# A mixture of experts with its first round outside the loop over rounds, the count of rounds made later, and other numbers of unread matmuls

**Trace summary.** How to read it: one execution, slowest core, us unless ns; L and a number is a source line. 1 busy time by engine, 2 the same in 40 slices (tenths; PEclk the granted TensorE clock), 3 DMA queues, 4 the chain that set the end, 5 groups by cost and what they waited for, 6 DMA issues and landing times.

```text
span 566.4 us, 7341 instructions
## 1 busy us (share of the span) xinstructions
PE 541.1 (96%) x2827; PEld 357.7 (63%) x2827; DVE 286.3 (51%) x498; ACT 196.1 (35%) x331; POOL 48.7 (9%) x55
## 2 busy tenths in 40 slices
PE   7999999999999998999999997999999999999991
PEld 4899789799777887545433435976687545433430
DVE  2677767648638567322221128699767322222127
ACT  3563343444435445212111114357634212111112
POOL 0300000000000001070000044000001070000001
PEclk9999999999999998999999999899998999999997
DMA  8999544545435573599999999991350599999921
GB/s 292 407 414 399 181 138 164 184 148 159 164 124 190 181 277 141 203 393 425 421 426 422 426 422 237 277 374 58 117 181 1 190 393 425 421 426 424 426 118 74
DMA packets 23171, 153.53 MB, mean 271 GB/s; under 512 B 2960, under 2 KB 3248, under 8 KB 5216
## 3 DMA queue, kind: packets, MB, share of 16 engines
q1 hardware_dynamic: 21520, 145.10, 67.5%
q0 software_dynamic: 1040, 6.26, 2.9%
q10 hardware_dynamic: 576, 1.70, 1.0%
HBM read 152.00 MB, written 1.05 MB: 270 GB/s over the span
## 4 chain that ended last, share of the span: by engine, by line
PE 87%; DVE 6%; ACT 2%; issue 2%; DMA 1%; DVEq 0%; SPq 0%; ACTq 0%
PE ps L751 20%; PE ps L594 14%; PE ps L773 10%; PE ps L536 8%; PE ps L822 5%; PE ps L921 5%; PE ps L784 5%; PE ps L660 4%; PE ps L671 3%; PE ps L1005 2%; PE ps L568 2%; DMA ring_low<-in_w_ret_in 1%; PE ps L721 1%; PE ps L761 1%; DVE z L1786 1%
## 5 line engine op out<-in xcount | busy, mean ns | idle before, releaser
L1381 DVE TENSOR_TENSOR ret_parts<-ring_low,ret_parts 128x1024 fp32r<-128x1024 f32 x61 | 74.6, 1224 | 64.7 <-ACT ret_parts L1110 64.5
L751 PE MATMUL ps<-ring_low,moe_work 128*64 128x512 f32 x400 | 100.2, 594 | 0.0
L1110 ACT ACTIVATE ret_parts<-ring_low 128x1024 fp32r<-128x1024 f32 x61 | 64.6, 1059 | 95.6 <-PE ps L594 50.6
L594 PE MATMUL ps<-ret_parts 128*128 128x512 f32 x336 | 78.8, 394 | 0.0
L594 PEld LDWEIGHTS ps<-ret_parts 128*128 128x128 f32 x336 | 62.9, 188 | 14.0 <-issue 1.0
L751 PEld LDWEIGHTS ps<-ring_low,moe_work 128*64 128x64 f32 x400 | 31.1, 137 | 54.0 <-issue 53.3
L1268 ACT ACTIVATE moe_parts<-ps 128x512 fp32r<-128x512 f32 x32 | 19.1, 597 | 122.1 <-PE ps L773 122.1
L1758 DVE TENSOR_TENSOR moe_parts<-ps,moe_parts 128x512 fp32r<-128x512 f32 x32 | 22.1, 692 | 75.5 <-ACT moe_parts L1268 75.5
L536 PE MATMUL ps<-ret_parts 128*128 128x256 f32 x384 | 46.7, 283 | 0.0
L536 PEld LDWEIGHTS ps<-ret_parts 128*128 128x128 f32 x384 | 46.3, 192 | 0.1
L773 PE MATMUL ps<-ring_low,moe_work 128*64 128x512 f32 x176 | 43.8, 598 | 0.0
(11 more groups left out here) (218 smaller groups left out, 635.6 us busy)
## 6 DMA issues: line engine op xcount, KB each, us to landing
ring_low<-in_w_moe_in SPq DMA_DIRECT2D x50, 1024.0 KB, 10.3
ring_low<-in_w_ret_in SPq DMA_DIRECT2D x22, 1024.0 KB, 11.6
ring_low<-in_w_moe_out SPq DMA_DIRECT2D x22, 1024.0 KB, 11.4
ring_high<-in_w_moe_in SPq DMA_DIRECT2D x14, 1024.0 KB, 10.5
ring_high<-in_w_moe_out SPq DMA_DIRECT2D x10, 1024.0 KB, 9.4
ring_low<-in_w_ret_out SPq DMA_DIRECT2D x8, 1024.0 KB, 4.9
ln_rows<-in_ln_rows POOLq DMA_DIRECT2D x4, 1024.0 KB, 12.5
ring_low<-in_w_swa_in SPq DMA_DIRECT2D x3, 1024.0 KB, 16.6
```

The costliest lines, as they stand in the source:

```text
L594: last = mm(ps[:, vg_bank(h, j, t), :], xT_parts[:, a, 2 * i + k, t * P:(t + 1) * P], w[:, b, k, :], start=(i == 0 and k == 0 and n == 0), ...
L751: last = mm(ps[e * SLOTS:(e + 1) * SLOTS, 4 + i % 2, :], xsT[:, half * KT // 2 + k, (2 * i + e) * SLOTS:(2 * i + e + 1) * SLOTS], w[e][:, ...
L1110: af(w_parts[:, p % SPLIT_BUFS, 0, :], ring_low[:, u % RET_RING, p % 2 * PIECE:(p % 2 + 1) * PIECE], ACT.Copy).then_inc(w_high, 1)
L1381: tt(w_parts[:, b, 1, :], ring_low[:, u % RET_RING, p % 2 * PIECE:(p % 2 + 1) * PIECE], w_parts[:, b, 0, :].bitcast(F32), ALU.subtract).th ...
```

**Old kernel.**

| what | value |
|---|---|
| median of three runs | 566.22 us |
| the profiled execution | 568.29 us, span 566.4 us |
| mean granted TensorE clock | 0.981 of full speed |
| TensorE matmul busy | 541.1 us (96%), 2827 instructions |
| VectorE busy | 286.3 us (51%), 498 instructions |
| ScalarE busy | 196.1 us (35%), 331 instructions |
| share of the chain that ended last | PE 87%, DVE 6%, ACT 2%, issue 2%, DMA 1% |
| TensorE's waits, 218 to 350 us | 1.2 us for `chosen`, 1.0 us for the one-hot matrix, 0.3 us for a scatter's input |
| TensorE's waits, 432 to 566 us | 0.8 us for the one-hot matrix, 0.3 us for a scatter's input, 0.2 us for a gather's copy |
| 220 to 226 us | clock 0.72, TensorE busy 5.59 us |
| 434 to 439 us | clock 1.00, TensorE busy 4.71 us |

**Computes.**

```python
def hier_moe(x, w_group, b_group, w_router, b_router, w_in, w_out):
    t = x.reshape(B * S, D)                       # 256 x 1024
    group_logits = t @ w_group + b_group          # 4 groups, the best one is kept
    g_gate = softmax(group_logits)[best group]
    sel_logits = (t @ w_router + b_router)[best group]   # 4 experts of that group
    top_val, top_idx = lax.top_k(sel_logits, 2)
    expert_w = one_hot(top_idx) * softmax(top_val)
    combine = one_hot(best group) * g_gate * expert_w
    for gi in range(4):
        h = jnp.einsum('td,edf->tef', t, w_in[gi])
        a, u = jnp.split(h, 2, axis=-1)
        act = jax.nn.silu(a) * u * combine[:, gi, :, None]
        out = out + jnp.einsum('tef,efd->td', act, w_out[gi])
    return out
x = layer_norm(DEEPNORM_ALPHA * x + ffn, ln_gain[i, 1], ln_bias[i, 1])
```

**Change tried.** The first round is emitted outside the loop on TensorE, ScalarE and VectorE; the loop over further rounds stands behind a branch that is taken over it when there is one round. The number of rounds is computed on VectorE behind the copies of the first gather and the rest of the one-hot matrix, and the weights of the slots with it. TensorE reads the number behind its first round, the other two in the middle of theirs. The one-hot matrix of a next round is no longer made in the middle of each round. The unread matmuls ahead of the ranks are 20 in the first mixture and 12 in the second (12 in both before), those behind them 9 (10 before).

```diff
@@ TensorE
                 pe.wait_ge(tri_ready, 1)
-                keep_busy(3, 12)
+                keep_busy(3, (20, 12)[L])
                 pe.wait_ge(chosen_ready, L + 1)
...
                     .then_inc(rank_ps, 1)
-                keep_busy(3, 10)
-                rounds = load_rounds(pe, L)
-
+                keep_busy(3, 9)
...
-                with pe.Fori(0, rounds) as r:
+                def one_round(r):
                     base = r * PAIRS
                     pe.wait_ge(m["onehot_ready"], 2 * r + 1)
                     pe.wait_ge(x_high, TT * L + TT)
...
+                one_round(0)
+                rounds = load_rounds(pe, L)
+                with pe.If(rounds > 1):
+                    with pe.Fori(1, rounds) as r:
+                        one_round(r)
@@ ScalarE
-                rounds = load_rounds(act, L)
-                with act.Fori(0, rounds) as r:
+                rounds = []
+
+                def one_round(r):
...
+                        if i == PAIRS // 2 and not rounds:
+                            rounds.append(load_rounds(act, L))
...
+                one_round(0)
+                with act.If(rounds[0] > 1):
+                    with act.Fori(1, rounds[0]) as r:
+                        one_round(r)
@@ VectorE
                     .then_inc(m["keys_ready"], 1)
 
-                then(nc.vector.tensor_reduce(n_over[0:1, 0:1], ps[0:1, 2, 2 * NE:3 * NE], AX.X, ALU.max))
-                then(tt(n_over[0:1, 1:ROUNDS_MAX], cst[0:1, C_OVER:C_OVER + ROUNDS_MAX - 1],
-                        n_over[0:1, 0:1].to_broadcast([1, ROUNDS_MAX - 1]), ALU.is_lt))
-                then(nc.vector.tensor_reduce(n_over[0:1, ROUNDS_MAX:ROUNDS_MAX + 1],
-                                             n_over[0:1, 1:ROUNDS_MAX], AX.X, ALU.add))
-                nc.vector.tensor_copy(more_rounds[0:1, 0:1], n_over[0:1, ROUNDS_MAX:ROUNDS_MAX + 1])\
-                    .then_inc(rounds_ready, 1)
...
                 token_to_slot(0, 0)
                 gather_low(L, 1)
 
-                then(tt(r_gate[:, :], r_gate[:, :], r_sum[:, :], ALU.mult))
...
-                   ALU.subtract).then_inc(combine_ready, 1)
-                rounds = load_rounds(dve, L)
-                with dve.Fori(0, rounds) as r:
+                def count_rounds():
+                    (the four instructions taken out above)
+                def combine_weights():
+                    (the five instructions taken out above)
+                rounds = []
+
+                def one_round(r):
...
                     gathered(0)
                     token_to_slot(r, 1)
+                    if not rounds:
+                        count_rounds()
+                        combine_weights()
                     gathered(1)
...
+                        if i == PAIRS // 2 and not rounds:
+                            rounds.append(load_rounds(dve, L))
...
-                        if i == PAIRS // 2:
-
-
-                            dve.wait_ge(m["onehot_ready"], 2 * r + 2)
-                            ts(key[:, :, :], key[:, :, :], -float(SLOTS), None, ALU.add)\
-                                .then_inc(m["keys_ready"], 1)
-                            token_to_slot(r + 1, 0)
...
+                one_round(0)
+                with dve.If(rounds[0] > 1):
+                    with dve.Fori(1, rounds[0]) as r:
+                        dve.wait_ge(m["onehot_ready"], 2 * r)
+                        ts(key[:, :, :], key[:, :, :], -float(SLOTS), None, ALU.add).then_inc(m["keys_ready"], 1)
+                        token_to_slot(r, 0)
+                        one_round(r)
```

More of the change, by code:

```diff
@@ L1713, in mixture @@
                 gather_low(L, 1)
-                then(tt(r_gate[:, :], r_gate[:, :], r_sum[:, :], ALU.mult))
[L1716 to L1720, removed]
-                   ALU.subtract).then_inc(combine_ready, 1)
-                rounds = load_rounds(dve, L)
-                with dve.Fori(0, rounds) as r:
+                def count_rounds():
+                    then(nc.vector.tensor_reduce(n_over[0:1, 0:1], ps[0:1, 2, 2 * NE:3 * NE], AX.X, ALU.max))
+                    then(tt(n_over[0:1, 1:ROUNDS_MAX], cst[0:1, C_OVER:C_OVER + ROUNDS_MAX - 1],
+                            n_over[0:1, 0:1].to_broadcast([1, ROUNDS_MAX - 1]), ALU.is_lt))
+                    then(nc.vector.tensor_reduce(n_over[0:1, ROUNDS_MAX:ROUNDS_MAX + 1],
+                                                 n_over[0:1, 1:ROUNDS_MAX], AX.X, ALU.add))
+                    nc.vector.tensor_copy(more_rounds[0:1, 0:1], n_over[0:1, ROUNDS_MAX:ROUNDS_MAX + 1])\
+                        .then_inc(rounds_ready, 1)
+                def combine_weights():
+                    then(tt(r_gate[:, :], r_gate[:, :], r_sum[:, :], ALU.mult))
+                    then(nc.vector.reciprocal(r_gate[:, :], r_gate[:, :]))
+                    then(tt(combine[:, :, :], weight[:, :, :], r_gate[:, :].unsqueeze(2).to_broadcast([P, TT, NE]),
+                            ALU.mult))
+                    then(nc.vector.tensor_copy(spread_weights[:, :, 0, :], combine[:, :, :]))
+                    tt(spread_weights[:, :, 1, :], combine[:, :, :], spread_weights[:, :, 0, :].bitcast(F32),
+                       ALU.subtract).then_inc(combine_ready, 1)
+                rounds = []
+                def one_round(r):
                     def gathered(part):
@@ L1794, in mixture @@
                     dve.wait_ge(m["z_added"], r * 3 + 3)
-                return rounds
+                one_round(0)
[5 more added lines that the diff above has]
+                        one_round(r)
+                return rounds[0]
             def swa_x_low_part(i):
```

**Predicted.** TensorE was taken to bound both mixtures. Gains of 0.9, 0.8 and 0.9 us (2.6), less 0.4 for VectorE's jumps and 0.4 for ScalarE's late copy, left 1.8 us net: 564.4 us, range 562.6 to 566.4.

**Effect.** The edit cost 2.4% of the run time.

The changed kernel took 579.6 us, the median of six runs (578.64 to 583.96); the kernel before, in six runs beside them, 565.96 us. The ratio is 1.0241, with a 95% interval of 1.0219 to 1.0263: the change made the kernel 13.6 us slower. The profiled execution took 579.16 us, its span 577.3 us.

What follows compares the result with a forecast made beforehand.

Steps and rivals of the forecast that it cites:

- the price of a jump: VectorE's jump over the loop's code at each mixture's end: about 0.2 us each, 0.4 us in all, lost.
- The rival: Jump targets fetched while DMA is full, 2 us each on VectorE in both mixtures: 568.0 us; only chance given: slower, 0.12.
- Slack that was none: Behind the first mixture, the 52 unread matmuls start 1.2 us later; ScalarE's copy comes only some 0.4 us late.
- The register load: TensorE's load behind the first mixture: a load about 1.0 us, the unread matmuls starting 1.2 us later.
- that half microsecond: First mixture, ahead of the first gather: TensorE's own register load, 0.5 us, goes.
- The gains: Earlier starts and a faster gather in the two mixtures, together 2.6 us, before the costs.
- (forecast 0.9): First mixture: without the count and TensorE's register load the first gather starts 0.9 us earlier.
- (forecast 0.8): First mixture's gather: eight more unread matmuls fill TensorE's idle time ahead of the ranks, 0.8 us back.
- in the second mixture start and gather gave 1.2 us (forecast 0.9): Second mixture: start 0.75 us earlier and 0.15 us of a wait for VectorE's copy gone, 0.9 us.

**Why the prediction was wrong.**

I had forecast 564.4 us, in a range of 562.6 to 566.4, and faster at odds of two to one. Measured were 579.6 us, 13.6 us slower than before.

**The main cause** is the branch with which TensorE, at the end of the first mixture, leaps over the code of a whole round. At its target the next instructions had to be fetched first: TensorE stood still for 8.94 us, ran 12 matmuls, and stood still for another 4.94 us. With TensorE's loop and branch left out and all else changed, the kernel took 564.9 us, 14.7 us less than the changed kernel. With the branch kept and only the loop's body cut to four matmuls, it took 565.18 us. So it is neither the branch nor the read of its condition, but the distance: a round is 576 matmuls on TensorE, each with a weight load (as the changed kernel's trace counts them from the first gather to the last scatter). The instruction transfers bear it out: 27 packets of 0.44 MB on the larger instruction queue of the changed kernel, against 23 of 0.38 MB both before and with the short body. The Trainium skill, "Runtime: NRT & Kernel Launch", section "Instruction fetch mechanics", says that a taken branch whose target lies outside the fetched window forces a DMA fetch before execution goes on, and that instructions come in blocks of 16 KiB. The traces agree: four more packets for two jumps, about 16 KB in each of the 27, and one of them some 3 us before TensorE goes on after each of the two waits.

**The step that failed** is the price of a jump: "a jump about 0.2, 0.4 us in all". I had read it from SyncE, whose loads of weights went on 1.24 us after the last one before its own such jump, taken 1.0 us of that for the register load, and carried the rest over to the other engines. No row showed the 1.0 us by itself, so the split was a guess. For VectorE and ScalarE the price was off by a little: the idle time of VectorE behind its jump went from 0.23 to 0.36 us in the first mixture and from 0.22 to 0.70 in the second, ScalarE's behind the first from 0.17 to 0.58, and so in every variant, whatever DMA did. Their rounds are short, 63 and 44 instructions between the first gather and the last scatter in the changed kernel's trace. TensorE's jump I had counted with the same 0.2 us, and it cost 13.9 us of waiting.

**The rival was named, but put on the wrong engine and priced too low.** I had written that a fetch might cost 2 us, on VectorE in both mixtures, and end at 568.0 us. I had set it aside because SyncE's gap of 1.24 us showed no large fetch. That gap lies in a stretch with DMA at a share of 1.00, so full DMA alone doesn't make a jump dear; but SyncE's round is only 48 loads with their waits, and its gap says nothing of a leap over TensorE's round. The 2 us were those of a store in an idle phase. With DMA idle the jump did cost 2.96 us (behind the second mixture) and 3.61 us (behind the first, with the weight loads held back). With DMA full, at a share of 1.0, it cost 8.94 us and then 4.94 us for the next stretch of code. The fetch is itself a DMA transfer, and it waits longer when the weights keep DMA full: the instruction packet came 5.9 us after the last scatter with DMA full, and within 1.3 us with the loads held back. Only in the first mixture does it matter, since TensorE has nothing left to do behind the second.

**Slack that was none.** I had reckoned that TensorE's delay behind the first mixture would cost only 0.4 us, since it was filled with 52 unread matmuls there. They run in order, so a late start delays what stands behind them in full: with these matmuls left out of the changed kernel it took 569.41 us, 10.2 us less.

**The register load**, which I had charged together with the jump with 1.2 us at this place, costs next to nothing there: with the short loop body, number read and branch taken, the unread matmuls start 1.28 us behind the start of the last scatter, for 1.05 us in the kernel before. The Trainium skill, "Advanced Engine Details and Errata", section "Control Flow Timing", gives about 108 ns for a compare-and-branch; the 0.23 us here hold the read as well, so the trace agrees only in that the branch costs no more than that. Ahead of the first gather, where the count had only just been made, the read did cost about 0.5 us in the kernel before (the gather started 0.54 us behind its input there and 0.06 us in the changed kernel), and that half microsecond did go.

**The gains** were right in mechanism and roughly in size. The first gather started 0.97 us earlier behind the router (forecast 0.9) and ran in 4.46 for 5.56 us, 1.1 us (forecast 0.8), at a granted clock of 1.00 where it had been 0.72; in the second mixture start and gather gave 1.2 us (forecast 0.9). Together 3.3 us against a forecast of 2.6. Of these, VectorE's branch in the second mixture takes 0.5 back. Without TensorE's branch, the median was 1.35 us under that of before, by the ratio 0 to 1.9 us (0.9966 to 1.0), at the edge of what can be measured. In that run's trace the attention took 1.4 us longer than before, from the transposes to the next router product, at a mean granted clock of 0.96 for 0.98, and the trace as a whole, its start left out, is 1.4 us shorter than that of the kernel before. With the short loop body the attention took 0.2 us longer than before and the trace is 2.5 us shorter. So most of the gain is there in one trace and half of it in the other; why the attention's clock differs between executions isn't settled.

**What to carry to other kernels.**

Before a first round is peeled off with a branch over the rest, ask how much code the branch leaps over on each engine, what DMA is doing when it is taken, and whether the engine has work on the path behind it; one engine's cheap jump says nothing of another's. Here it hurt on TensorE, whose round is the longest. An "issue" wait of microseconds right behind a branch, with an extra packet on the instruction queue, points to a fetch and not to a dependency; leaving the loop out, or shortening its body, shows it.

Matmuls that only keep the engine busy cost nothing as long as they end before the next input comes. When anything ahead of them slips, as here, they move onto the path: 10.2 us for these 52.

**What the runs showed of the hardware that was not expected.**

- The fetch behind a jump comes in steps. Behind the first mixture the second wait came exactly 12 matmuls behind the first in all four kernels that leap over the round, whether these were unread ones or, with the 52 left out, transposes: 4.94 us and 4.67 us with DMA full, 2.50 us where 2.67 us of another wait lay in between, 0.27 us with DMA empty. Behind the second mixture 40 unread matmuls ran on after the first wait without a second one, so the 12 belong to this place in the code.
- A fixed number of unread matmuls is a bet on the clock. In the changed kernel's trace the 20 ahead of the ranks took 2.34 us and ended in time. In the execution without the 52 behind the mixture, the clock had fallen already in the router (granted clock 0.68 from 209 to 212 us and 0.51 from there to 217 us, for 1.00 in the changed kernel's trace), and the same 20 took 4.43 us, or 0.22 us each; timeline of TensorE there:

```profile
209.50 3.13 PE L721 MATMUL ps<-w_router,moe_work 128*128 128x20 f32 x16 [0.25 <-ACT moe_work L1197]
212.46 4.43 PE L710 MATMUL ps<-tri_ones 128*128 128x256 bf16 x20
216.69 0.22 PE L728 MATMUL ps<-chosen,tri_ones 128*128 128x16 bf16 x1
```

  From the router's product to the first gather it was 8.66 us there, against 5.96 us in the changed kernel's trace: 2.7 us more. At 0.22 us each the eight added matmuls are 1.8 us of that by estimate, more than the 1.1 us that the faster gather had won.
